# The last residual rows of two tiles added in memory by transfers instead of on VectorE, and combinations of the first pair at other steps

## What was changed

The rows `x` of tile 1 and three quarters of the columns of tile 0 are stored to the outputs ahead of the pairs' loads. At the end their gated rows in `mixed` are scaled by ScalarE in four parts (two halves of tile 1, a half and a quarter of tile 0), and GpSimd issues a transfer for each that adds it to the output in memory. VectorE keeps the last quarter of tile 0 and the four pieces of tile 2. In the first pair the combinations `G` and `E`, the splits of `E`, `H5` and `G`, and the first joins, squares and takes stand at later steps.

```diff
-END_ORDER = [(1, 0), (1, 1), (1, 2), (1, 3), (0, 0), (0, 1), (0, 2), (2, 0), (2, 1), (2, 2), (2, 3)]
+SCALED = [(1, 0, D // 2), (1, D // 2, D), (0, 0, D // 2), (0, D // 2, 3 * D // 4)]
+END_ORDER = [(0, 3), (2, 0), (2, 1), (2, 2), (2, 3)]
...
-    for i, entry in ((9, "H1"), (10, "G"), (11, "E")):
+    for i, entry in ((9, "H1"), (13, "G"), (15, "E")):
         put(FIRST_PAIR, i, "combine", entry)
-    for i, entry in ((11, "H1"), (13, "E"), (15, "H5"), (22, "G"), (34, "H3")):
+    for i, entry in ((11, "H1"), (17, "E"), (19, "H5"), (25, "G"), (34, "H3")):
         put(FIRST_PAIR, i, "round_combined", entry)
         put(FIRST_PAIR, i + 2, "split_combined", entry)
...
-        put(c, 29, "pair_gate", p, 3)
+        put(c, 35, "pair_gate", p, 3)
...
-            joins = (27, 1), (42, "rest"), (44, 2), (57, 4), (61, 5)
-            squares = (22, 0), (31, 1), (47, 2), (52, 3), (60, 4), (64, 5)
-            takes = (26, 0), (34, 1), (50, 2), (56, 3), (63, 4), (67, 5)
+            joins = (34, 1), (42, "rest"), (44, 2), (57, 4), (61, 5)
+            squares = (28, 0), (37, 1), (47, 2), (52, 3), (60, 4), (64, 5)
+            takes = (32, 0), (40, 1), (50, 2), (56, 3), (63, 4), (67, 5)
...
-    for i, j in ((47, 0), (48, 1), (50, 2), (50, 3)):
-        put(c, i, "piece_end", 1, j)
+    put(c, 48, "scale_half", 0)
+    put(c, 50, "scale_half", 1)
     put(c, 52, "y_end", 0)
     put(c, 54, "invert_end", 0)
-    put(c, 54, "piece_end", 0, 0)
-    put(c, 55, "piece_end", 0, 1)
-    put(c, 55, "scale_piece", 0, 3)
-    pre(len(CHUNKS), "y_sum", 2)
+    put(c, 54, "scale_half", 2)
+    put(c, 55, "y_sum", 2)
     pre(len(CHUNKS), "join", p, 5)
     pre(len(CHUNKS), "square", p, 5)
-    pre(len(CHUNKS), "piece_end", 0, 2)
+    pre(len(CHUNKS), "piece_end", 0, 3)
     pre(len(CHUNKS), "take", p, 5)
     pre(len(CHUNKS), "y_end", 2)
     pre(len(CHUNKS), "invert_end", 2)
+    pre(len(CHUNKS), "scale_half", 3)
...
+            sp.wait_ge(x_ready, len(X_ORDER))
+            sp.dma_start(y_sample[0, 0:P, :], x[:, 1, :]).then_inc(base_stored, 16)
+            sp.dma_start(y_prompt[0][:, 0:3 * D // 4], x[:, 0, 0:3 * D // 4]).then_inc(base_stored, 16)
+
             for p, (c, _) in enumerate(PAIRS):
...
-            cols = slice(3 * PIECE, 4 * PIECE)
-            pool.wait_ge(piece_scaled, 1)
-            pool.tensor_tensor(x[:, 0, cols], x[:, 0, cols], mixed[:, 0, cols], ALU.add).then_inc(piece_added, 1)
+            pool.wait_ge(base_stored, 16 * 2)
+            for n, (t, begin, end) in enumerate(SCALED):
+                pool.wait_ge(half_scaled, n + 1)
+                dst = y_prompt[0] if t == 0 else y_sample[0, 0:P, :]
+                pool.dma_start(dst[:, begin:end], mixed[:, t, begin:end], accum_op=ALU.add).then_inc(grown_y, 16)
...
-                elif what == "scale_piece":
...
+                elif what == "scale_half":
+                    t, begin, end = SCALED[e[1]]
+                    act.wait_ge(inverted, PAIR_END.index(t) + 1)
+                    act.activation(mixed[:, t, begin:end], mixed[:, t, begin:end], ACT.Copy, scale=stat[:, 3, t:t + 1])\
+                        .then_inc(half_scaled, 1)
```

More of the change, by code:

```diff
@@ L781, in hybrid_step @@
         x_ready = sem("x_ready")
-        piece_scaled = sem("piece_scaled")
-        piece_added = sem("piece_added")
+        inverted = sem("inverted")
+        half_scaled = sem("half_scaled")
+        base_stored = sem("base_stored")
+        grown_y = sem("grown_y")
         x_squared = sem("x_squared")
@@ L1028, in _ @@
                         sp.dma_start(raw[:, slot, :], w[:, k * CW:(k + 4) * CW]).then_inc(raw_in[slot], 16)
-            def store_piece(t, j):
+            for n, (t, j) in enumerate(END_ORDER):
+                sp.wait_ge(x_ready, len(X_ORDER) + n + 1)
                 dst = y_prompt[0] if t == 0 else y_sample[0, (t - 1) * P:t * P, :]
@@ L1033, in store_piece @@
                 sp.dma_start(dst[:, cols], x[:, t, cols]).then_inc(stored, 16)
[L1035 to L1042, removed]
+            sp.wait_ge(stored, 16 * len(END_ORDER))
+            sp.wait_ge(grown_y, 16 * len(SCALED))
             sp.wait_ge(k_stored, 16)
@@ L1905, in add_piece, with invert_y @@
                                          in1=x[:, t, cols], op0=ALU.mult, op1=ALU.add).then_inc(x_ready, 1)
[L1907 to L1913, removed]
+            def invert_y(t):
+                wait_acc(dve, LAST[0], t)
+                dve.wait_ge(y_root, PLACE[t] + 1)
                 then_own(dve.reciprocal(stat[:, 3, t:t + 1], stat[:, 2, t:t + 1]))
             def residual_end(t):
-                invert_y(0, t)
+                invert_y(t)
                 dve.wait_ge(x_again, 16 * TOKS)
@@ L2385, in part @@
                 elif what == "invert_end":
-                    invert_y(1, e[1])
+                    t = e[1]
+                    wait_acc(dve, PAIRS[-1][t < 2], t)
+                    dve.wait_ge(y_root, TOKS + PAIR_END.index(t) + 1)
+                    dve.reciprocal(stat[:, 3, t:t + 1], stat[:, 2, t:t + 1]).then_inc(inverted, 1)
+                elif what == "piece_end":
+                    dve.wait_ge(inverted, PAIR_END.index(e[1]) + 1)
                     dve.wait_ge(x_ready, len(X_ORDER))
-                elif what == "piece_end":
                     add_piece(*e[1:])
```

## What the kernel has to compute

```python
    if l % 2 == 0:
        ...
    else:
        u_c, g_c, u_d, v_d, g_d = jnp.split(proj, ODD_SPLITS, axis=-1)
        o = jnp.concatenate([
            jax.nn.silu(g_c) * multiscale_pool(u_c, pool_w[j], pool_scale[j]),
            jax.nn.silu(g_d) * spatial_gating(u_d, v_d, sgu_norm[j], sgu_w[j], sgu_b[j])], axis=-1)
    x = x + gate * rmsnorm(o @ w_out[l], norm_post[l])
```

## Baseline

| what | value |
|---|---|
| time, median of 3 runs | 1109.66 us (1109.39 to 1110.69) |
| the profiled execution's own time | 1109.84 us |
| its span in the profile | 1108.0 us |
| TensorE busy with matmuls | 1079.7 us, 97% of the span |
| VectorE busy | 756.6 us, 68% |
| ScalarE busy | 462.9 us, 42% |
| GpSimd busy | 55.1 us, 5% |
| chain that ended last | PE 87%, DMA 5%, DVE 5%, ACT 2%, issue 1% |

### Its profile

How to read it: one execution, slowest core, us unless ns; L and a number is a source line. 1 busy time by engine, 2 the same in 40 slices (tenths; PEclk the granted TensorE clock), 3 DMA queues, 4 the chain that set the end, 5 groups by cost and what they waited for, 6 DMA issues and landing times.

```text
span 1108.0 us, 13716 instructions
## 1 busy us (share of the span) xinstructions
PE 1079.7 (97%) x5308; PEld 867.4 (78%) x5308; DVE 756.6 (68%) x1092; ACT 462.9 (42%) x745; POOL 55.1 (5%) x91
## 2 busy tenths in 40 slices
PE   6999999999999999999999999999999999999995
PEld 4576687887878878788887788888888888887884
DVE  4555565766677786699956745487756766389777
ACT  4333334433636342243346842323343322275553
POOL 1000010000000000000010000000000000002120
PEclk9999999999999999999999999999999999999998
DMA  9998866454545577667884244445544655577966
GB/s 379 416 401 335 335 243 251 167 228 159 221 187 212 212 279 297 237 229 291 309 329 175 76 152 163 161 171 190 175 171 187 228 193 187 170 163 146 305 149 170
DMA packets 42208, 250.68 MB, mean 226 GB/s; under 512 B 5104, under 2 KB 5216, under 8 KB 16800
## 3 DMA queue, kind: packets, MB, share of 16 engines
q1 hardware_dynamic: 28656, 186.66, 43.8%
q0 software_dynamic: 10800, 58.88, 17.7%
q10 hardware_dynamic: 2688, 4.26, 1.3%
HBM read 246.06 MB, written 3.72 MB: 225 GB/s over the span
## 4 chain that ended last, share of the span: by engine, by line
PE 87%; DMA 5%; DVE 5%; ACT 2%; issue 1%; POOL 0%; DVEq 0%; ACTq 0%; SPq 0%
PE bank L1267 23%; PE bank L1269 22%; PE bank L1268 22%; DMA raw_first<-in_ada_first 3%; PE bank L1330 2%; PE bank L1215 2%; PE bank L1216 2%; PE bank L1217 2%; PE bank L1412 2%; DMA raw<-in_w_out 1%; PE bank L1351 1%; DVE w_lo L1877 1%; PE bank L1476 1%; PE bank L1428 1%; PE bank L1391 1%
## 5 line engine op out<-in xcount | busy, mean ns | idle before, releaser
L1267 PE MATMUL bank<-w_hi,h_op 128*128 128x512 f32 x1036 | 419.4, 405 | 2.1 <-DVE h_op L2124 1.6
L1269 PE MATMUL bank<-w_hi,h_op 128*128 128x512 f32 x1036 | 405.1, 391 | 0.0
L1268 PE MATMUL bank<-w_lo,h_op 128*128 128x512 f32 x1036 | 404.1, 390 | 0.0
L1877 DVE TENSOR_TENSOR w_lo<-raw,w_hi 128x1024 fp32r<-128x1024 f32 x210 | 256.3, 1222 | 146.3 <-ACT w_hi L1526 145.9
L1526 ACT ACTIVATE w_hi<-raw 128x1024 fp32r<-128x1024 f32 x210 | 220.4, 1056 | 199.4 <-PE bank L1269 162.5
L1267 PEld LDWEIGHTS bank<-w_hi,h_op 128*128 128x128 f32 x1036 | 194.7, 188 | 54.3 <-issue 16.4
L1269 PEld LDWEIGHTS bank<-w_hi,h_op 128*128 128x128 f32 x1036 | 194.5, 188 | 42.0
L1268 PEld LDWEIGHTS bank<-w_lo,h_op 128*128 128x128 f32 x1036 | 195.0, 188 | 36.8
L1881 DVE SCALAR_TENSOR_TENSOR dot_raw<-dot_raw,cond_sb 128x2048 f32<-128x2048 f32 x32 | 72.9, 2279 | 0.0
L1709 ACT ACTIVATE probs_t<-bank 128x384 f32<-128x384 f32 (+1 forms) x36 | 15.2, 421 | 83.0 <-PE bank L1435 83.0
L1881 DVE SCALAR_TENSOR_TENSOR late_junk<-raw,cond_half 128x1024 bf16<-128x1024 f32 x32 | 39.0, 1220 | 1.3 <-DMA cond_half<-cond_rows 1.3
(11 more groups left out here) (298 smaller groups left out, 1291.0 us busy)
## 6 DMA issues: line engine op xcount, KB each, us to landing
raw<-in_w_in SPq DMA_DIRECT2D x68, 1024.0 KB, 5.2
dot_raw<-in_ada_tiles POOLq DMA_DIRECT2D x32, 1024.0 KB, 5.1
raw<-in_w_out SPq DMA_DIRECT2D x28, 1024.0 KB, 6.6
raw_first<-in_ada_first SPq DMA_DIRECT2D x21, 1024.0 KB, 12.6
raw<-in_ada_groups SPq DMA_DIRECT2D x16, 1024.0 KB, 6.7
raw<-in_ada_halves SPq DMA_DIRECT2D x16, 1024.0 KB, 4.8
open_raw<-in_w_in SPq DMA_DIRECT2D x24, 512.0 KB, 12.9
raw<-in_w_out POOLq DMA_DIRECT2D x24, 512.0 KB, 8.0
```

The costliest lines, as they stand in the source:

```text
L1267: pe.matmul(out, operand(layer, kind, 0, k, t), hi, start=k == begin, stop=False)
L1268: pe.matmul(out, operand(layer, kind, 0, k, t), lo, start=False, stop=False)
L1269: last = pe.matmul(out, operand(layer, kind, 1, k, t), hi, start=False, stop=k == end)
L1877: dve.tensor_tensor(lo, src, hi.bitcast(F32), ALU.subtract).then_inc(lo_ready, 1)
```

## Measured

Change in run time: +0.31%.

| | before | after |
|---|---|---|
| time, median | 1109.66 us | 1113.47 us (7 runs, 1112.01 to 1115.03) |
| the profiled execution's own time | 1109.84 us | 1112.04 us |
| its span in the profile | 1108.0 us | 1110.1 us |
| VectorE busy | 756.6 us | 752.3 us |
| ScalarE busy | 462.9 us | 466.6 us |

The kernel became slower: ratio 1.0031, 95% interval 1.0019 to 1.0043, about 3.4 us (the medians differ by 3.8). Its profiled execution is one of its quickest, so this trace explains 2.1 us of span; the rest shows in the spread of its runs, 3 us against 1.3 before the change.

The account below looks back on a forecast made before the run. It took TensorE as the limit in the pairs' stretch and VectorE's pieces ahead of the join as the tail's delay; 0.5 + 1.6 - 0.2 = 1.9 us gave 1107.7 us, range 1106.0 to 1110.2.

Parts of the forecast that it names:

- 0.5 us won at the first pair: Stretch with the pairs: earlier weight splits let adding transfers of weights start sooner; 0.5 us counted of at most 1.3.
- 1.6 us at the tail: After the last matmul: VectorE freed of tile 0 and 1 pieces, join and all of tile 2 start 1.6 us earlier.
- 0.2 us lost to the new transfers: End of kernel: tile 0's last scaled part lands about with tile 2's last store or up to 2 us later; 0.2 off.
- the 1.3 us of waits: From 970 us on TensorE waits on VectorE only twice, 0.7 and 0.6 us; the most the first pair could win back.
- the join would follow the last matmul at once: Tail: the join, which started at 1098.35 behind two pieces of tile 0, could start near 1096.75.
- the last adding transfer: Tail: tile 0's last scaled part, issued near 1099.3, lands 5.3 to 8.0 us later, between 1104.6 and 1107.3.
- The way to a slower kernel that the prediction thought the strongest: End: added output rows queue behind each other and the stores, landing 12 us or more after issue; about 1112.5 us.
- The stores of x beforehand: Ahead of the pairs' loads: they go out while the transfers have room and cost nothing.

## Review

### Why the prediction was wrong

The prediction was 1107.7 us (the sum gives 1107.76): 0.5 us won at the first pair, 1.6 us at the tail, 0.2 us lost to the new transfers. Measured was 1113.47 us. Of the two gains, the first pair's turned into a loss of 3.1 us (1113.47 us against 1110.36 with its steps put back), and the tail's, 1.4 us with the transfers counted, into nothing (1110.36 us against 1110.02 for the kernel before, within the noise).

**1. The main cause: the operand H5 comes too late for TensorE.** With G, E and H5 alone put back to their steps the changed kernel took 1110.75 us instead of 1113.47; with the new steps alone in the kernel before, and its tail untouched, the time was 1113.34 us, the loss of the whole change. The prediction took this half for a gain of 0.5 us. It saw that the operands come closer to their use, but let that only shrink the gain, from the 1.3 us of waits to 0.5, and did not work out when H5 would be ready. The step that failed is this one: the term is a loss. The two short waits did shrink, from 1.3 us to 0.5, and a new one of 3.0 us came. VectorE's timeline before the change, from the combination G to the split of H5 (start, duration in us, engine, line, operation):

```profile
989.62 1.22 DVE L2160 SCALAR_TENSOR_TENSOR o_full<-o_full 128x1024 f32<-128x1024 f32 x1
990.87 1.23 DVE L2164 TENSOR_TENSOR o_full<-o_full 128x1024 f32<-128x1024 f32 x1
992.01 1.22 DVE L1877 TENSOR_TENSOR w_lo<-raw,w_hi 128x1024 fp32r<-128x1024 f32 x1
993.15 1.22 DVE L2176 TENSOR_TENSOR h_op<-o_full,h_op 128x1024 fp32r<-128x1024 f32 x1
994.28 1.22 DVE L1877 TENSOR_TENSOR w_lo<-raw,w_hi 128x1024 fp32r<-128x1024 f32 x1
995.42 1.22 DVE L2176 TENSOR_TENSOR o_low<-o_full,o_low 128x1024 fp32r<-128x1024 f32 x1
996.55 1.22 DVE L1877 TENSOR_TENSOR w_lo<-raw,w_hi 128x1024 fp32r<-128x1024 f32 x1
997.69 1.29 DVE L2172 TENSOR_TENSOR h_lo<-o_full,h_hi 128x512 fp32r<-128x512 f32 x2
```

and after it:

```profile
990.54 1.22 DVE L1879 TENSOR_TENSOR w_lo<-raw,w_hi 128x1024 fp32r<-128x1024 f32 x1 [0.94 <-ACT w_hi L1529]
991.68 1.22 DVE L2159 SCALAR_TENSOR_TENSOR o_full<-o_full 128x1024 f32<-128x1024 f32 x1
992.82 1.22 DVE L2175 TENSOR_TENSOR h_op<-o_full,h_op 128x1024 fp32r<-128x1024 f32 x1
993.95 1.22 DVE L1879 TENSOR_TENSOR w_lo<-raw,w_hi 128x1024 fp32r<-128x1024 f32 x1
995.09 1.22 DVE L2163 TENSOR_TENSOR o_full<-o_full 128x1024 f32<-128x1024 f32 x1
996.23 1.22 DVE L1879 TENSOR_TENSOR w_lo<-raw,w_hi 128x1024 fp32r<-128x1024 f32 x1
998.39 1.23 DVE L1879 TENSOR_TENSOR w_late<-raw,w_late 128x1024 fp32r<-128x1024 f32 x1 [0.94 <-ACT w_late L1529]
999.53 1.22 DVE L2175 TENSOR_TENSOR o_low<-o_full,o_low 128x1024 fp32r<-128x1024 f32 x1
1000.66 1.22 DVE L2182 TENSOR_TENSOR raw<-raw 128x1024 f32<-128x1024 f32 x1
1001.80 1.22 DVE L1879 TENSOR_TENSOR w_lo<-raw,w_hi 128x1024 fp32r<-128x1024 f32 x1
1002.93 1.28 DVE L2171 TENSOR_TENSOR h_lo<-o_full,h_hi 128x512 fp32r<-128x512 f32 x2
```

The split of H5 starts at 1002.93 instead of 997.69. Two more splits of weights and one sum of weights (`raw<-raw`) now stand ahead of it, 1.14 us each by the starts, and VectorE is idle twice for 0.94 us (the brackets): 3.4 + 1.9 = 5.3 us. Both gaps come through ScalarE, whose work has an order of its own in the timetable. At the first, VectorE used to make G, which needed nothing from ScalarE; now a split stands there, whose weights ScalarE rounds only from 989.47. At the second, ScalarE had stood still for 2.97 us before it could round E, with the weights' rounding queued behind:

```profile
989.47 1.99 ACT L1529 ACTIVATE w_hi<-raw 128x1024 fp32r<-128x1024 f32 x2
...
996.35 1.06 ACT L1660 ACTIVATE o_low<-o_full 128x1024 fp32r<-128x1024 f32 x1 [2.97 <-DVE o_full L2163]
```

So the later steps did not only reorder VectorE's work. On an engine that had no gap before (busy 14.97 us of the 15 from 990 to 1005) they opened gaps (13.52 after), and TensorE, at its limit in this stretch, paid: it was busy 11.47 of those 15 us instead of 13.72. The first matmul with H5 starts at 1004.37 instead of 1002.44. Not all of this is H5's: the split of the weights that this matmul also needs ends at 1003.02 instead of 1002.38, so by these rows 0.6 us would have stayed, and the split of H5, now behind it, makes the other 1.3. At the last matmul 1.49 us are left.

**2. The wait costs more than its length in some executions.** In the run with only the second pair's gate row loaded early the profiled execution took 1114.99 us. TensorE waited the same 3.0 us, and then the clock was at half: the matmuls behind the wait start 0.43 us apart

```profile
1005.00 0.63 PE L1219 MATMUL bank<-w_lo,h_hi 128*128 128x512 f32 x1
1005.43 0.63 PE L1220 MATMUL bank<-w_hi,h_lo 128*128 128x512 f32 x1
```

where the changed kernel's profiled execution has them 0.23 apart:

```profile
1004.68 0.40 PE L1219 MATMUL bank<-w_lo,h_hi 128*128 128x512 f32 x1
1004.91 0.39 PE L1220 MATMUL bank<-w_hi,h_lo 128*128 128x512 f32 x1
```

Its last matmul starts at 1100.56, 2.87 us later than in the changed kernel's profiled execution (1097.69), and its time is 2.95 us more. The Trainium skill, "TensorE: Matmul & The Clock Gate", section "Wait — 56ns, not 53.3ns?", gives 426.7 and 215.7 ns between matmuls of 512 columns at the two levels; the trace agrees at half clock (0.43) and is a little slower at full (0.23). The Trainium skill, on the same page in the section "What's actually happening", says that the number of matmuls at the lower clock when a kernel starts differs between runs of one kernel; here two executions with the same wait differ so in the middle of the kernel. With the wait, runs spread from 1111.7 to 1115.0 us; with all of the first pair's steps put back, from 1109.9 to 1111.2, with the operands' alone from 1110.2 to 1112.5, and those of the kernel before from 1109.3 to 1111.9, most of them below 1110.4. The mean granted clock that is on record for every execution fits: in the changed kernel and in the run with the early gate row, the six executions under 1112.5 us have 0.996 and the nine above 0.992 to 0.995. That those in between lost their time to a shorter stretch at half clock is likely, but no trace of one was taken. With the new steps alone in the kernel before the order is looser (0.994 in the quickest, 1111.94 us), and its profile shows why time can go elsewhere: the clock stayed full, but ScalarE waited until 1083.64 for an adding transfer of weights, against 1081.04 before the change, and VectorE's last piece, in the old tail that had no room, ended 2.6 us later (1106.32 instead of 1103.73). In the changed kernel's profile, with the adding transfers issued at the same instants, ScalarE went on at 1081.14; what made the landing differ is open.

**3. The tail: VectorE's part was right, the price of the transfers was not.** That the join would follow the last matmul at once was right: with the first pair's steps put back the last matmul starts at 1095.75, the join at 1096.19, and VectorE's last piece ends at 1101.37 instead of 1103.73. But the kernel took 1110.36 us, no gain. The second step that failed is the one that took only 0.2 us off. It asked when the last adding transfer (tile 0's second, which it called the third) would land, and that came out right: the adding transfers landed after 5.3 to 7.1 us, against 5.3 to 8.0 assumed. It did not ask what these transfers do to the plain stores beside them. With tile 0's two adding transfers left out (those outputs then lack their gated rows) the stores landed in 2.7 us instead of 5.9, and the kernel took 1106.84 us. So tile 0's transfers cost 3.5 us, not 0.2, against a gain of 3.2 us, not 1.6. From the start of the last matmul to the end of the span it is 11.8 us before the change, 12.4 with all adding transfers and 8.8 without tile 0's. The stretches of the tail with them (columns: us, busy PE, PEld, DVE, ACT, POOL with their instructions, PE clock, share of the 16 transfer engines, GB/s):

```profile
1099.00:1101.00 2.00, 0.00 (x0) 0.00 (x0) 2.00 (x4) 0.00 (x0) 0.85 (x1) 0.50 1.07 267
1101.00:1103.00 2.00, 0.00 (x0) 0.00 (x0) 0.37 (x1) 0.00 (x0) 0.00 (x0) 0.50 1.00 246
1103.00:1105.00 2.00, 0.00 (x0) 0.00 (x0) 0.00 (x0) 0.00 (x0) 0.00 (x0) 0.50 1.19 225
1105.00:1107.00 2.00, 0.00 (x0) 0.00 (x0) 0.00 (x0) 0.00 (x0) 0.00 (x0) 0.50 0.88 322
```

and without them:

```profile
1099.00:1101.00 2.00, 0.00 (x0) 0.00 (x0) 1.97 (x4) 0.17 (x1) 0.00 (x0) 0.52 0.84 249
1101.00:1103.00 2.00, 0.00 (x0) 0.00 (x0) 0.87 (x2) 0.00 (x0) 0.00 (x0) 0.50 1.06 350
1103.00:1105.00 2.00, 0.00 (x0) 0.00 (x0) 0.00 (x0) 0.00 (x0) 0.00 (x0) 0.50 0.40 130
```

With tile 0's additions the transfer engines are full until 1105, nearly so until 1107, and move 225 to 267 GB/s for most of that time. Without them the stores move up to 350 GB/s and are through in the stretch from 1103. As an estimate, the 768 KB of additions at 225 GB/s, the slowest of these stretches, are 3.5 us of all the engines, near the difference measured; no stretch shows the additions by themselves. The Trainium skill, "DMA: Bandwidth & Descriptors", section "Issuing engines are not separate DMA queues", says that transfers started by ScalarE, SyncE or GpSimd run on the same 16 DMA engines and interleave; the trace agrees, with SyncE's stores landing in 5.9 us beside GpSimd's additions instead of 2.7. The gain of 3.2 us holds only where tile 0's rows cost nothing. It is more than the 1.6 forecast, because VectorE ends 1.9 us earlier (1101.87 instead of 1103.73) and, with tile 0's stores gone from the end as well, the tile-2 stores landed in 2.7 us where the last four before the change took 3.7. The way to a slower kernel that the prediction thought the strongest, additions that land 12 us or more after their issue and so about 1112.5 us, did not happen; that its figure comes within 1 us of the measured time is chance.

**4. The stores of x beforehand cost TensorE no wait**, as forecast. In the changed kernel they were issued at 935.8 and 936.3 us and landed 8.4 and 10.3 us later; TensorE had no wait from 930 us until those of the first pair, near 1000.

### What to carry to other kernels

When the operands of an engine at its limit are prepared by an engine with no gap, count for each operand what will stand ahead of it in the new order, and what the third engine's queue will be blocked on meanwhile; "the same work in another order" is not free there. Work moved from an engine to transfers at the very end must be priced by what the transfer engines have left: not only when the new transfer lands, but how much later the others do. A wait of some microseconds on TensorE should be priced at the wait plus, in some executions, a stretch at half clock.

### What the runs showed of the hardware

- The same idle stretch of 3.0 us left the clock at full in two profiled executions (the changed kernel, and the new steps alone) and took it to half in a third, from about 1003.5 to about 1010.4 us, for 2.87 us more at the last matmul. TensorE had been busy until 1001.3 or 1001.4 in all three.
- Adding transfers of 256 and 512 KB from on-chip memory to the outputs landed after 5.3 to 7.2 us, much as those of weights (512 KB) from HBM to on-chip memory do at best (5.3; 8.0 in the median), where plain stores of 256 KB landed after 2.5.
- Plain stores of 256 KB landed after 5.9 us in the median beside 768 KB of additions and after 2.7 without them. SyncE was also held longer in issuing a store: 0.33 to 0.34 us without these additions, up to 1.32 with them.
